# The two tiles of a pass one behind the other through output projection, ConvFFNs, pooling mixer and norms

**Profile.** The page is one execution under the profiler, slowest core; times in us unless marked ns, Lnnn a source line. Parts: engine busy times, 40 slices in busy tenths (PEclk is TensorE's granted clock), DMA queues, the critical chain, the costliest instruction groups (busy, mean ns, idle before and its releaser), DMA issues.

```text
span 2493.7 us, 44050 instructions; the slowest of 8 cores (2445.6 to 2493.7 us)
## 1 busy us (share of the span) xinstructions
PE 1929.0 (77%) x14445; PEld 1271.7 (51%) x14445; DVE 1516.8 (61%) x2998; ACT 1133.7 (45%) x2164; POOL 810.1 (32%) x825
## 2 busy tenths in 40 slices
PE   5957699939978856699938995975736699818997
PEld 3645556616654545555514554544623366515664
DVE  3857667358727757668448834875733587247852
ACT  3646545316615646556305623555631265105641
POOL 1334313253402245214253410515515233072320
PEclk8968788869988978899969997997865799958998
DMA  5421245536663221245524544321048544513443
GB/s 113 84 53 35 35 81 96 95 52 132 110 109 75 52 70 35 35 81 101 94 48 104 105 89 111 67 62 52 20 80 197 166 86 88 101 26 79 86 88 86
DMA packets 71701, 204.45 MB, mean 82 GB/s; under 512 B 5954, under 2 KB 40914, under 8 KB 58961
## 3 DMA queue, kind: packets, MB, share of 16 engines
q0 software_dynamic: 23856, 141.40, 32.3%
q1 hardware_dynamic: 47624, 60.23, 8.1%
HBM read 321.83 MB, written 21.18 MB: 138 GB/s over the span
## 4 chain that ended last, share of the span: by engine, by line
PE 65%; DVE 9%; DMA 8%; POOL 6%; issue 6%; ACT 5%; SPq 0%; DVEq 0%; ACTq 0%; POOLq 0%
PE pb L1484 27%; PE pb L1499 13%; PE pb L848 8%; POOL arena L1616 4%; PE pb L1040 3%; DVE arena L780 2%; PE pb L1025 2%; PE pb L1389 2%; DMA o_srec<-arena 2%; PE pb L1491 2%; ACT arena L1122 2%; DVE arena L1211 1%; DMA arena<-st_rec 1%; PE pb L771 1%; DMA yp<-arena 1%
## 5 line engine op out<-in xcount | busy, mean ns | idle before, releaser
L1849 DVE SCALAR_TENSOR_TENSOR arena<-pb,vecs_sb,arena 128x384 f32<-128x384 f32 (+1 forms) x1488 | 765.4, 569 | 178.9 <-ACT arena L1528 144.8
L1484 PE MATMUL pb<-arena 128*128 128x386 bf16 (+1 forms) x4224 | 694.7, 327 | 6.1 <-DVE arena L780 4.4
L1484 PEld LDWEIGHTS pb<-arena 128*128 128x128 bf16 x4224 | 417.7, 99 | 278.4 <-issue 26.7
L1528 ACT ACTIVATE arena<-pb,vecs_sb 128x384 f32<-128x384 f32 (+1 forms) x528 | 345.0, 654 | 256.2 <-PE pb L1484 250.7
L1452 POOL TENSOR_TENSOR arena<-arena 128x384 bf16<-128x384 f32 (+1 forms) x264 | 253.2, 959 | 460.7 <-ACT arena L1520 357.1
L1499 PE MATMUL pb<-arena 128*128 128x384 bf16 (+1 forms) x2112 | 344.5, 321 | 0.2 <-DMA arena<-w_down 0.2
L739 ACT ACTIVATE arena<-xT 128x384 bf16<-128x384 f32 (+1 forms) x240 | 118.0, 505 | 473.9 <-DVE xT L1567 290.0
L1122 ACT ACTIVATE arena<-pb 128x512 bf16<-128x512 f32 (+1 forms) x463 | 232.9, 608 | 134.5 <-PE pb L1011 47.4
L1499 PEld LDWEIGHTS pb<-arena 128*128 128x128 bf16 x2112 | 207.8, 98 | 123.1 <-issue 1.0
L848 PE MATMUL pb<-arena 128*128 128x387 bf16 (+3 forms) x1536 | 258.1, 326 | 10.0 <-DVE arena L1849 6.9
L1567 DVE TENSOR_TENSOR xT<-pb,xT 128x384 f32<-128x384 f32 (+1 forms) x96 | 51.7, 538 | 283.6 <-PE pb L1499 283.6
(11 more groups left out here) (190 smaller groups left out, 2110.0 us busy)
## 6 DMA issues: line engine op xcount, KB each, us to landing
arena<-w_up POOLq DMA_DIRECT2D x66, 1024.0 KB, 9.2
arena<-w_down POOLq DMA_DIRECT2D x48, 704.0 KB, 7.2
arena<-w_in POOLq DMA_DIRECT2D x24, 1024.0 KB, 8.7
arena<-scr SPq DMA_DIRECT2D x34, 512.0 KB, 5.6
arena<-st_rec SPq DMA_DIRECT2D x16, 512.0 KB, 6.5
o_srec<-arena SPq DMA_DIRECT2D x16, 512.0 KB, 7.2
arena<-xp SPq DMA_DIRECT2D x14, 512.0 KB
yp<-arena SPq DMA_DIRECT2D x14, 512.0 KB, 3.2
```

The lines of the kernel that those rows point to most:

```text
L1484: ins = pe.e.matmul(pb[:, 0:t.n + 2], lhsT=w[:, ab, kc, (i % 2) * 128:(i % 2 + 1) * 128], rhs=b["xn"][:, kc, t.c0:t.c0 + t.n + 2], start=( ...
L1528: act.e.activation(out=b["t0"][c % 6][:, 0:t.n], in_=R.of(k, sg, "up", idx, ab)[:, 2:2 + t.n], func=AF.Identity, bias=self.vcol(fcb, fc), ...
L1849: i = dve.e.scalar_tensor_tensor(out=out[:, off:off + m], in0=pb[:, off + tap:off + tap + m], scalar=w, in1=out[:, off:off + m], op0=ALU.m ...
```

**Starting point.**

| what | before |
|---|---|
| time, median of 3 runs | 2506.29 us (2472.39 to 2609.34) |
| profiled execution: its own time, its span | 2495.23 us, 2493.7 us |
| TensorE matmuls busy | 1929.0 us (77%) |
| VectorE, ScalarE, GpSimd busy | 1516.8, 1133.7, 810.1 us |
| TensorE's share of the chain that ended last | 65% |
| mean granted TensorE clock of the profiled core | 0.859 |

**Task.**

```python
def pool_mixer(h, prev, start_pos, w_grp, scale):
...
    for gi, win in enumerate(POOL_WINDOWS):
...
        wsum = csum[:, off:off + L, lo:hi] - csum[:, off - win:off - win + L, lo:hi]
...
        pooled = wsum / cnt - hf[..., lo:hi]
        outs.append(jnp.einsum('blc,ce->ble', pooled, w_grp[gi].astype(jnp.float32)))
    out = jnp.concatenate(outs, axis=-1) * scale.astype(jnp.float32)
...
def conv_ffn(h, prev, w_up, conv_w, conv_b, w_down):
    u = jnp.einsum('bld,df->blf', h, w_up)
    uc, buf = causal_dwconv(prev, u, conv_w)
    uc = uc + conv_b.astype(uc.dtype)
    a, b = uc[..., :D_FF], uc[..., D_FF:]
    return jnp.einsum('blf,fd->bld', jax.nn.silu(a) * b, w_down), buf
```

**Change tried.** Both tiles still go through every stage, but tile 0 ahead of tile 1. The up-projection takes its bands in a new order (`up_bands`, pairs of band and tile), the down-projection does all 8 slices for tile 0 and then for tile 1 from the last slice back, with six buffers and ten loads in place of eight. Norm, window sums and pooled differences of a tile stand where its data is complete; in the first two passes the second tile's pooling matmuls stand inside the up-projection of F1. The halves of the first ConvFFN's norm and of the final norm are placed likewise. The diff, cut to its core:

```diff
+INSERT = 2
...
-            b["wd"] = [A([128, 22, 128], BF16) for _ in range(3)]
+            b["wd"] = [A([128, 22, 128], BF16) for _ in range(6)]
...
+        down = [(0, dc) for dc in range(8)] + [(1, dc) for dc in reversed(range(8))]
+        return down if sg in ("M", "Y") else [(ti, dc) for ti in range(2) for dc in range(8)]
+
+    def last_block(self, sg, ti):
+        return 0 if ti and sg in ("M", "Y") else 7
+
+    def up_bands(self):
+
+        return [(0, 0), (1, 0), (2, 0), (0, 1), (1, 1)] + [(u - ti, ti) for u in range(3, 11) for ti in range(2)] + [(10, 1)]
+
+    def up_items(self):
+
+        return [(2 * u + j, ti) for u, ti in self.up_bands() for j in range(2)]
...
+                if ti and dc >= 4:
+                    self.dve_ffn_norm(dve, k, st, 0, 0, range(2 * dc - 8, 2 * dc - 6))
...
+        loads = self.down_loads()
+
+        def load_down(q):
+            ti, dc, slot, prev = loads[q]
+            if prev is not None:
+                pool.wait_ge(S["dn"], k, sg, *prev)
+            pool.e.dma_start(out=b["wd"][slot].rearrange("p i d -> p (i d)"), in_=self.w_down[l, dc]).then_inc(*S["ldd%d" % slot].mark(k, sg, ti, dc))
         if st.last:
             self.pool_state_edge(pool, k, sg, b, "fcw%d" % l, NFC)
-        for idx in range(22 * nt):
-            i, t = idx // nt, tiles[idx % nt]
-            if i % 2 == 0 and idx % nt == 0:
-                u = i // 2
+        for idx, (i, ti) in enumerate(self.up_items()):
+            u, t = i // 2, tiles[ti]
+            if i % 2 == 0 and ti == 1 and u >= 1:
+
                 if u + 2 < 11:
-                    if u >= 1:
-                        pool.wait_ge(S["up"], k, sg, (2 * (u - 1) + 1) * nt + nt - 1, 1)
-                        if st.last:
-                            pool.wait_ge(S["so"], k, sg, u - 1)
+                    pool.wait_ge(S["up"], k, sg, self.up_at(2 * u - 1, 1), 1)
+                    if st.last:
+                        pool.wait_ge(S["so"], k, sg, u - 1)
                     self.pool_up(pool, k, l, u + 2)
+                elif u == 9:
+                    for q in range(3):
+                        load_down(q)
                 else:
-                    load_down(u + 2 - 11)
+                    for q in range(3, 6):
+                        load_down(q)
...
+        for q in range(8, 10):
+            load_down(q)
+        if l == 0:
+            self.pool_pool_tile(pool, k, st, 0)
+
+    def down_loads(self):
+
+
+        return [(0, dc, dc % 6, (0, dc - 6) if dc >= 6 else None) for dc in range(8)] + [(1, 1, 1, (1, 7)), (1, 0, 0, (1, 6))]
...
-        for i in range(22):
-            u = i // 2
+        for idx, (i, ti) in enumerate(self.up_items()):
+            u, t = i // 2, tiles[ti]
             w = b["w"][u % 3]
-            pe.wait_ge(S["ldw%d" % (u % 3)], k, sg, u)
-            for ti, t in enumerate(tiles):
-                for ab in range(2):
-                    idx = i * nt + ti
-                    pb = self.ring.take(pe, (k, sg, "up", idx, ab), S["cv"], k, sg, 2 * idx + ab, "end")
-                    for kc in range(8):
-                        pe.wait_ge(S["xn"], *self.xkey(k, sg, ti, kc))
-                        ins = pe.e.matmul(pb[:, 0:t.n + 2], lhsT=w[:, ab, kc, (i % 2) * 128:(i % 2 + 1) * 128], rhs=b["xn"][:, kc, t.c0:t.c0 + t.n + 2], start=(kc == 0), stop=(kc == 7))
-                    ins.then_inc(*S["up"].mark(k, sg, idx, ab))
-            if st.last and i % 2 == 1:
+            if idx == 2 * INSERT and l and not st.last:
+                self.pe_pool_tile(pe, k, st, 1)
+            if ti == 0:
+                pe.wait_ge(S["ldw%d" % (u % 3)], k, sg, u)
+            for ab in range(2):
+                pb = self.ring.take(pe, (k, sg, "up", idx, ab), S["cv"], k, sg, 2 * idx + ab, "end")
+                for kc in range(8):
+                    pe.wait_ge(S["xn"], *self.xkey(k, sg, ti, kc))
+                    ins = pe.e.matmul(pb[:, 0:t.n + 2], lhsT=w[:, ab, kc, (i % 2) * 128:(i % 2 + 1) * 128], rhs=b["xn"][:, kc, t.c0:t.c0 + t.n + 2], start=(kc == 0), stop=(kc == 7))
+                ins.then_inc(*S["up"].mark(k, sg, idx, ab))
...
+        where = {(ti, dc): (tl, slot) for tl, dc, slot, _ in self.down_loads() for ti in range(tl, 2)}
+        for n, (ti, dc) in enumerate(self.norm_order(st, nxt)):
+            t, (tl, slot) = tiles[ti], where[ti, dc]
+            pe.wait_ge(S["ldd%d" % slot], k, sg, tl, dc)
+            pb = self.ring.take(pe, (k, sg, "dn", ti, dc), S["x"], k, sg, ti, dc)
+            for i in range(22):
+                pe.wait_ge(S["h"], k, sg, self.up_at(i, ti))
+                ins = pe.e.matmul(pb[:, 0:t.n], lhsT=b["wd"][slot][:, i, :], rhs=b["hT"][:, i, t.c0:t.c0 + t.n], start=(i == 0), stop=(i == 21))
+            ins.then_inc(*S["dn"].mark(k, sg, ti, dc))
+            self.pe_stats(pe, k, st, nxt, n - 1)
...
+            if l and not st.last:
+
+                if 1 <= idx <= 3:
+                    for dc in ((0, 1), (2, 3, 4), (5, 6, 7))[idx - 1]:
+                        self.dve_pooled(dve, k, st, 1, dc)
+                if idx == 2 * INSERT:
+                    self.dve_pool_add(dve, k, st, 1)
+                    S["x"].table[k, "M", "end"] = S["x"].n
+                if idx == 6:
+                    self.dve_ffn_norm(dve, k, st, l, 1, range(8))
+                    self.dve_halo(dve, k, st, sg, b)
...
+            elif 1 <= idx <= 4:
+                self.dve_ffn_norm(dve, k, st, l, 1, range(2 * idx - 2, 2 * idx))
+                if idx == 4:
...
+            if 10 <= n < 14:
+                blocks = range(2 * n - 20, 2 * n - 18)
+                if l:
+                    self.dve_final_norm(dve, k, st, 0, blocks)
+                else:
+                    self.dve_pool_norm(dve, k, st, 0, blocks)
+            elif n >= 14 and l == 0:
+                for q in range(3 * n - 42, 3 * n - 39):
+                    self.dve_pooled(dve, k, st, 0, q)
...
+        self.pool_up(pool, k, 1, 2)
+        self.pool_pool_tile(pool, k, st, 1)
...
+        for dc in range(6, 8):
+            self.dve_pooled(dve, k, st, 0, dc)
+        self.dve_pool_norm(dve, k, st, 1, range(8))
+        self.dve_pool_add(dve, k, st, 0)
...
+    def pe_pool_tile(self, pe, k, st, ti):
+        S, b, t = self.S, self.B[k]["M"], st.tiles()[ti]
+        for dco in range(8):
+            gi, eo = dco // 2, dco % 2
+            pb = self.ring.take(pe, (k, "M", ti, dco), S["x"], k, "M", ti, dco)
+            for ci in range(2):
+                for g in range(2 if st.last and ti else 1):
+                    pe.wait_ge(S["pl"], k, g, ti, 2 * gi + ci)
+                i = pe.e.matmul(pb[:, 0:t.n], lhsT=b["pw"][:, gi, ci, eo * 128:(eo + 1) * 128], rhs=b["PL"][:, 2 * gi + ci, t.c0:t.c0 + t.n], start=(ci == 0), stop=(ci == 1))
+            i.then_inc(*S["dn"].mark(k, "M", ti, dco))
+            if dco >= 3 and (st.last or ti == 0):
+                self.pe_stats(pe, k, st, "F1", 8 * ti + dco - 3)
+        for n in range(8 * ti + 5, 8 * ti + 8) if st.last or ti == 0 else ():
+            self.pe_stats(pe, k, st, "F1", n)
```

More of the change, by code:

```diff
@@ L467, in stage_buffers @@
             b["wo"] = A([128, 2, 8, 512], BF16)
[L468 to L473, removed]
+        if stage in ("F0", "F1"):
+            b["xn"] = A([128, 8, 3 + NT], BF16)[:, :, 1:]
+            if stage == "F0":
+                b["hT"] = A([128, 22, NT], BF16)
+                assert self.aoff <= W_AT
+                self.aoff = W_AT
+                b["w"] = [A([128, 2, 8, 256], BF16) for _ in range(3)]
+            else:
+                b["w"] = [A([128, 2, 8, 256], BF16) for _ in range(3)]
+                b["hT"] = A([128, 22, NT], BF16)
+                assert self.aoff <= W_AT + 3 * 4096
+            self.aoff = W_AT + 3 * 4096 + 320
             b["t0"] = [A([128, TW], F32) for _ in range(6)]
@@ L646, in enter @@
             return
+        if stage == "F1" and not st.last:
+            q.wait_ge(S["x"], k, "M", 0, 7)
+            return
         q.wait_ge(S["x"], k, {"F0": "O", "M": "F0", "F1": "M", "Y": "F1"}[stage], "end")
@@ L739, in act_square, with act_squares @@
         act.e.activation(out=self.sq[q % 4][:, 0:t.n], in_=self.xT[:, dc, t.c0:t.c0 + t.n], func=AF.Square).then_inc(*S["sqA"].mark(k, sg, ti, dc))
[L741 to L749, removed]
-            for ti, t in enumerate(tiles):
-                self.act_factor(act, k, sg, t, ti)
+    def act_squares(self, act, k, st, sg, src, ti):
+        t = st.tiles()[ti]
+        for tj, dc in self.norm_order(st, sg):
+            if tj == ti:
+                act.wait_ge(self.S["x"], k, src, ti, dc)
+                self.act_square(act, k, sg, t, ti, dc)
+        self.act_factor(act, k, sg, t, ti)
     def act_factor(self, act, k, sg, t, ti):
         S, n, rs = self.S, t.n, self.rs[ti]
-        act.wait_ge(S["nm"], k, sg, ti, 7)
+        act.wait_ge(S["nm"], k, sg, ti, self.last_block(sg, ti))
```

(131 more changed lines are left out.)

226 lines of the change are left out of this document (72 added, 154 removed).

**After the run.** Run time went up by 20.5%.

| what | before | after |
|---|---|---|
| time, median of 4 runs | 2489.34 us (2467.26 to 2609.34) | 2985.35 us (2960.04 to 3117.01) |
| profiled execution: its own time, its span | 2495.23 us, 2493.7 us | 2992.41 us, 2990.6 us |
| TensorE matmuls busy | 1929.0 us (77%) | 2053.8 us (69%) |
| mean granted TensorE clock of the profiled core | 0.859 | 0.811 |

The ratio is 1.2053, with a 95% interval of 1.1895 to 1.2212: slower by a fifth. Ratios leave out executions in which one die ran at a lower clock than the other, so the execution of 3117.01 us plays no part in them.

What follows compares the result with a forecast made beforehand. TensorE was taken to bound the kernel in both ConvFFNs. From 2506 us before, plus 400 of waits for up weights and 80 for the clock, less 150 gained, came about 2830 us, range 2710 to 2950.

Steps and rivals of the forecast that it cites:

- The direction: Whole kernel: predicted slower by over 2% with chance 0.90, within 2% 0.03, faster by over 2% 0.07.
- 400 us of waits: Up-projections of both ConvFFNs: TensorE waits about 8.8 us for up weights, 48 times over three passes, some 400 us.
- 80 for the clock: TensorE in the up-projections: a clock that falls in the weight waits adds perhaps 80 us, under 2 us a wait.
- 150 gained: Pooling mixer and norms: TensorE idle time filled by the other tile's work, 150 us gained.
- 110 of the 164 us idle around the pooling mixer: Pooling mixer: one tile's pooling beside the other's projections removes some 110 us of TensorE's 164 us idle there.
- 40 us from norms: Norms ahead of the first ConvFFN and at the end of a pass: another 40 us of idle time goes.

**Why the prediction was right in direction and short by 155 us.**

Forecast were 2830 us, 2710 to 2950; measured 2985.35. The direction and the main cause were right, the range was missed on the high side. The change itself was missed by a little more: its three terms, 400 us of waits, 80 for the clock and 150 gained, make 330 us, and between the two medians lie 496 (the forecast stood on 2506 us for the kernel before, 17 above the later median, and its terms add up to 2836).

**The main cause: up weights that leave too late.** The change lets tile 0 run two bands ahead with three weight buffers, and GpSimd asks for a band just ahead of the last two items before its use (an item is 16 matmuls, one block of 128 features of one tile). The forecast took the 4.8 us by which GpSimd's queue trails, added 9.2 us from request to landing and took off 5.2 us of TensorE's work in between: 8.8 us a wait, 400 us in all. The trace after the change shows 380.1 us in 49 waits where there were none, landing 8.8 us in the median. Three runs make it the cause. With only the order of bands altered, so that six items stand between the request and the use, the waits were 19.7 us and the time 1.0100 times the old one (1.0054 to 1.0146) instead of 1.2053. With the new order and the place of the requests that goes with it put alone into the old kernel, the waits were 373.7 us and the time 2952.74 us. With the order kept and the request moved two items forward the waits were 147.8 us and the time 2736.91 us; the same sum had given 150 and 2720.

**The clock: right in kind, too small.** 80 us were set aside for a clock that falls in the waits. Behind a wait the trace shows it at 0.50 (1.2 GHz) for about 4 us, then at 1.00. On the two profiled cores the up matmuls were busy 113.1 us longer (807.8 against 694.7) and the down matmuls 16.2 (360.7 against 344.5), 129 together. Not all of that is the waits. Both cores had stretches at a granted clock of 0.81, and most of the 16 us are one of them, a down-projection of the second pass, 72.7 us long instead of 59.6, with little over 1 us of waits in it; what lowered the clock there stays open. On cores 6 and 7, without such a stretch in either execution, the two sums come to 115 and 119 us. With the order and its requests alone in the old kernel, the up matmuls were busy 771 to 782 us on the eight cores, 97 to 110 more than the 672 to 674 of the old kernel's cores without such a stretch. The Trainium skill describes this pattern, in "TensorE: Matmul & The Clock Gate", section "HAM oscillation — how this bites in real kernels": bursts of matmuls parted by waits for DMA, each starting at half clock, in its case with bursts shorter than the waits. By that rule, the trace agrees: 13 matmuls at 301 ns, then 163 ns, though here the burst ahead of the wait was the longer one (13.55 us against 8.93).

**The gain of 150 us: this is the step that failed.** The forecast took 110 of the 164 us idle around the pooling mixer, and 40 us from norms, as gone. The spans of the two profiled executions differ by 496.9 us; waits for up weights (380.1), waits for down weights (14.0 more) and the longer busy time of the up and down matmuls (113.1 + 16.2) make 523.4 together, so everything else gained some 27 us, not 150 (27 and 12 by the same sum on cores 6 and 7). And with the order of bands mended it gained nothing: 1% slower than the old kernel, with 32.5 us of waits for weights left in it. The stages of that run and of the old kernel on their profiled cores, from TensorE's first and last matmuls, in us:

| stage | old kernel, passes 1 to 3 | change with the order mended |
|---|---|---|
| first ConvFFN | 176.5, 178.2, 198.4 | 168.1, 186.1, 200.8 |
| pooling mixer | 58.3, 63.7, 94.1 | 27.3, 29.6, 86.7 |
| second ConvFFN | 153.4, 178.4, 198.9 | 198.3, 216.5, 202.0 |

The gap of the pooling mixer shrank by 72.5 us, and the second ConvFFN of the first two passes grew by 83.0: the gain was given back one stage on. The forecast counted the second tile's pooling as hidden behind the next up-projection, but the change has TensorE come to it behind only four items of tile 0 (10.5 us), and its result is not ready then (a later place was not tried). In the second pass of that run TensorE waits 18.83 us for the first pooled tile's residual, 11.65 inside the up-projection amid the second tile's pooling and 9.01 for its norm. The first two come at the end of chains of engines that work in order. VectorE, blocked on GpSimd's sums, holds back work that is ready behind them; GpSimd, out of sum buffers, stands 18.67 us for VectorE; and its sums for the second tile then hold back the products of the up-projection, for which ScalarE stands 13.70 us. The third is the chain of the second tile's norm. Doing only one of the one to four levels of window sums for the prompt took 39 us off (0.9943 times the old kernel instead of 1.0100), and of the three waits it left 8.39, 4.51 and 9.00 us. So the sums are a part of it; what the rest is was not settled. In the last pass the mixer's gap shrank only by 7.4 us, since there the second tile's pooling still ends ahead of the up-projection.

Of the 40 us from norms nothing was left. The stretches outside these stages (ahead of the first ConvFFN, between two passes, behind the last) went from 337.5, 359.9, 469.2 and 27.3 us to 333.4, 357.8, 465.7 and 18.1, 19 us less. But the first ConvFFN, among whose items a norm now stands, took 7.9 and 2.4 us more in the second and third pass, and in the first one too it grew: the 176.5 us of the table come from a clock of 0.81 that the old kernel's profiled core had there, and cores 2 to 7 of the same execution took 153 us, 15 less than the 168.1 with the order mended.

So of the 166 us by which the change was missed, the gain that was not there makes 123 (150 forecast, 27 found), the clock 49 (80 forecast, 129 found on the profiled cores) and the down weights, which the forecast left at nothing, 14; the waits for up weights were over-estimated by 20.

**What to carry to other kernels.**

Before an order of work is changed under a fixed number of weight buffers, count for each load what lies between the place where its request stands in its queue and its use: the wait is the lag of that queue + landing - work in between, and here that sum gave 8.8 and 3.1 us where 7.9 and 3.1 were measured. An order in which one tile runs ahead holds every weight buffer longer by the lead, so lead and buffers are to be counted together (more buffers were not tried here). And idle time that an overlap is to fill is only worth what the filling engines can finish before the waiting engine needs the result; a chain that in-order engines pass back and forth moves with the work.

**What the runs showed of the hardware that was not expected.**

VectorE's norm ahead of pooling slowed to half its pace beside GpSimd's additions. In the old kernel 16 of its operations took 8.56 us while GpSimd stood idle (0.54 us each); after the change 8 of them took 8.24 us (1.03 each), with GpSimd's additions between them at 1.1 us each:

```profile
1267.98 8.56 DVE L1660 SCALAR_TENSOR_TENSOR arena<-xT,vecs_sb,arena 128x384 f32<-128x384 f32 x16 [3.48 <-ACT arena L758]
```

```profile
1539.91 8.24 DVE L1772 SCALAR_TENSOR_TENSOR arena<-xT,vecs_sb,arena 128x384 f32<-128x384 f32 x8
```

The Trainium skill says, in "SBUF — State Buffer", section "SBUF: two separate sides", that a VectorE operation with two SBUF inputs and a GpSimd operation that reads SBUF lock each other out for a whole instruction. By that, the trace agrees: the two engines look as if they took turns. So work moved beside other work was not of the same length: by an estimate, 8.24 us less 8 times 0.54, 4 us of the second pass's gap is this alone.

A granted clock of 0.81, neither 0.50 nor 1.00, came to pairs of cores. In the old kernel's profiled execution cores 0 and 1 had it for some 160 us, from 318 us of their spans on; with the change cores 2 and 3 had 228 and 242 us of it, the first at 319 us, and cores 4 and 5 243 us each, from about 1744 us on. The other cores of these executions had none, and none of the eight had any in the profiled executions of the four experiments. In such a stretch 22 matmuls of a down-projection took 4.5 us from its first slice to its last, where they took 3.7 at a clock of 1.00. What brings it is not shown.
